# Attention output computed feature-major in a hybrid decoder trunk on eight cores

## The diff under test

The PV product becomes one matmul with `Vaug` (65 columns) stationary and `pt` (up to 512 queries) moving, so its output has 64 features and the denominator row on partitions. At each head's end VectorE takes the reciprocal of the denominator row (one partition, 512 elements), TensorE spreads it over 64 partitions by a matmul with a row of ones, VectorE copies that out and multiplies. The transposes of `att` go. Each head's output lies on 64 partitions of `catA`, so the output projection takes 4 steps of 128 rows and 8 steps of 64 rows per output chunk where it took 8 of 128, with the attention rows of `w_out` loaded as `woutA`.

```diff
+    onesrow = sb.alloc("onesrow", [128, 64], BF16)
...
-        wout = sb.alloc("wout", [128, KC, D], BF16)
+        wout = sb.alloc("wout", [128, 4, D], BF16)
+        woutA = sb.alloc("woutA", [128, 8, D], BF16)
...
-        catT = sb.alloc("catT", [128, 8, NT], BF16)
-        att = sb.alloc("att", [128, 4, 512], BF16)
+        catT = sb.alloc("catT", [128, 4, NT], BF16)
+        catA = sb.alloc("catA", [128, 8, NT], BF16)
+        rb = sb.alloc("rb", [128, NT], BF16)
+        rbc = sb.alloc("rbc", [128, NT], BF16)
...
-                ck_ = lambda k: "catT_u" if k < 4 else ("catT", k - 4)
-                proj_fm(wout, "wout", KC, 0, lambda k: catT[:, k, :], ck_, range(KC), l, evac_y)
+                for oc in range(KC):
+                    bank, bkey = nextB()
+                    for k in range(4):
+                        P.op("pe", lambda e, k=k, oc=oc, bank=bank: e.matmul(
+                            bank[:, :], lhsT=wout[:, k, oc * 128:(oc + 1) * 128], rhs=catT[:, k, :],
+                            start=(k == 0), stop=False), reads=[("wout", 0), "catT_u"], writes=[bkey])
+                    for hh in range(8):
+                        P.op("pe", lambda e, hh=hh, oc=oc, bank=bank: e.matmul(
+                            bank[:, :], lhsT=woutA[0:64, hh, oc * 128:(oc + 1) * 128], rhs=catA[0:64, hh, :],
+                            start=False, stop=(hh == 7)), reads=["woutA", ("catA", hh)], writes=[bkey])
+                    evac_y(oc, bank, bkey)
...
-                ov = ob[:, 0:260].rearrange("p (q c) -> p q c", q=4)
-                for qs in range(n0 // 128, 4):
-                    first = (kb == 0 and qs == 0)
-                    lastmm = (kb == nkb - 1) and (qs == 3)
-                    P.op("pe", lambda e, ptt=ptt, qs=qs, kb=kb, h=h, first=first, lastmm=lastmm, ov=ov: e.matmul(
-                        ov[:, qs, 0:65], lhsT=ptt[:, qs * 128:(qs + 1) * 128], rhs=Vaug[:, kb, h, :],
-                        start=first, stop=lastmm, skip_group_check=True), reads=[("pt", pi), "Vaug"], writes=[okey])
+                P.op("pe", lambda e, ptt=ptt, kb=kb, h=h, n0=n0, ob=ob, nkb=nkb: e.matmul(
+                    ob[0:65, n0:NT], lhsT=Vaug[:, kb, h, :], rhs=ptt[:, n0:NT],
+                    start=(kb == 0), stop=(kb == nkb - 1)), reads=[("pt", pi), "Vaug"], writes=[okey])
                 if kb == nkb - 1:
-                    P.op("dve", lambda e, ov=ov: e.reciprocal(out=rden[:], in_=ov[:, :, 64]), reads=[okey], writes=["rden"])
-                    P.op("dve", lambda e, ov=ov, h=h: e.tensor_tensor(
-                        out=att[:, :, h * 64:(h + 1) * 64], in0=ov[:, :, 0:64], in1=rden[:].unsqueeze(2).to_broadcast([128, 4, 64]),
-                        op=ALU.mult), reads=[okey, "rden"], writes=["att"])
+                    def _recip(e, ob=ob):
+                        with nc.allow_low_precision("1/denominator feeds a bf16 broadcast matmul"):
+                            return e.reciprocal(out=rb[64:65, :], in_=ob[64:65, 0:NT])
+                    P.op("dve", _recip, reads=[okey], writes=["rb"])
+                    bank, bk = nextB()
+                    P.op("pe", lambda e, bank=bank: e.matmul(bank[0:64, :], lhsT=onesrow[64:65, 0:64], rhs=rb[64:65, :],
+                                                             start=True, stop=True), reads=["rb", "onesrow"], writes=[bk])
+                    P.op("dve", lambda e, bank=bank: e.tensor_copy(out=rbc[0:64, :], in_=bank[0:64, :]), reads=[bk], writes=["rbc"])
+                    P.op("dve", lambda e, ob=ob, h=h: e.tensor_tensor(
+                        out=catA[0:64, h, :], in0=ob[0:64, 0:NT], in1=rbc[0:64, :], op=ALU.mult),
+                        reads=[okey, "rbc"], writes=[("catA", h)])
...
-            transposes(att, lambda cc: catT[:, 4 + cc, :], lambda cc: ("catT", cc))
             pend = make_tail(j)
+            pend.pop(0)()
```

More of the change, by code:

```diff
@@ L197, in build @@
     vec = sb.alloc("vec", [128, L, NV], F32)
-    cstf = sb.alloc("cstf", [128, 256], F32)
     identb = sb.alloc("identb", [128, 128], BF16)
@@ L214, in build @@
     base_mark = sb.mark()
+    cstf = sb.alloc("cstf", [128, 256], F32)
     cur = {"hT": hT1, "offload": False}
@@ L254, in build @@
     P.op("dve", lambda e: e.memset(onesC[:], 1.0 / 512), writes=["onesC"])
+    P.op("dve", lambda e: e.memset(onesrow[:], 1.0), writes=["onesrow"])
     P.op("dve", lambda e: e.memset(epsc[:], EPS), writes=["epsc"])
@@ L572, in wloads @@
             if stage == 0:
-                load_w(wout, w_out[l], KC, D, "wout", after=[("qtile", 0), ("kst", 0), ("kst", 1)])
+                load_w(wout, w_out[l][0:512, :], 4, D, "wout", after=[("qtile", 0), ("kst", 0), ("kst", 1)])
+                dma("pool", woutA[0:64, :, :], w_out[l][512:1024, :].rearrange("(h r) c -> r h c", r=64),
+                    [("kst", 0), ("kst", 1)], ["woutA"], "wl%d" % (wq["i"] % 4))
+                wq["i"] += 1
             elif stage == 1:
@@ L593, in transposes @@
                         out=pT[:, qs * 128:(qs + 1) * 128], in_=src[:, qs, cc * 128:(cc + 1) * 128], identity=identb[:]),
-                        reads=["att" if src is att else "otok", "identb"], writes=["pT"])
+                        reads=["otok", "identb"], writes=["pT"])
                 P.op("dve", lambda e, cc=cc: e.tensor_copy(out=dst_of(cc), in_=pT[:, 0:NT]), reads=["pT"], writes=[dkey_of(cc)])
```

## The program it belongs to

```python
def forgetting_attention(q, k, v, log_f):      # (B, S, 8 heads, 64)
    cum = jnp.cumsum(log_f, axis=1).transpose(0, 2, 1)
    for i in range(S // Q_BLOCK):
        logits = jnp.einsum("bqhd,bkhd->bhqk", qb, kb) * scale
        logits = logits + cum[:, :, q0:kl, None] - cum[:, :, None, :kl]
        p = jax.nn.softmax(jnp.where(mask, logits, NEG_INF), axis=-1)
        outs.append(jnp.einsum("bhqk,bkhd->bqhd", p.astype(vb.dtype), vb))
...
    return jnp.concatenate([u, att], axis=-1) @ w_out   # u: 512 conv channels
```

## Baseline

| what | value |
|---|---|
| time, median of 3 executions | 6851.79 us (6551.63 to 6933.7) |
| profiled execution, its own time | 6551.63 us |
| its span (slowest core; cores 6507.1 to 6550.1) | 6550.1 us |
| busy: PE, ACT, DVE, POOL | 5193.1, 2495.0, 1824.4, 1396.6 us |
| granted TensorE clock, mean of this core | 0.838 |
| the same in 1700 to 1900 us (attention, first layer) | 0.74 |
| PV matmuls, both layers (L731) | 8448 of 128x65, 767.1 us busy |
| ten exponentials of 128x512 in a row (L717) | 5.05 us |

### Profiler output for the unedited kernel

One profiled execution on the slowest core, in us unless ns is written; L12 is line 12 of the kernel. 1 busy time (PEld: TensorE's weight loads), 2 busy tenths in 40 slices (PEclk: granted clock), 3 DMA queues, 4 the chain that ended last, 5 costly groups with the idle time before them and its releaser, 6 DMA issues.

```text
span 6550.1 us, 108794 instructions; the slowest of 8 cores (6507.1 to 6550.1 us)
## 1 busy us (share of the span) xinstructions
PE 5193.1 (79%) x36565; PEld 3238.4 (49%) x36784; DVE 1824.4 (28%) x3156; ACT 2495.0 (38%) x5169; POOL 1396.6 (21%) x1509
## 2 busy tenths in 40 slices
PE   6888457888894698998968884578888947899898
PEld 2333223444452577777723332234444425777777
DVE  4222134333324112222142221343333241221222
ACT  2333223556761233333223332235666612332332
POOL 1000123322223122222210001233222231222222
PEclk9999677777776799999979996778777868999999
DMA  3111321211112601001031103212111134110100
GB/s 82 46 46 33 70 45 58 67 55 43 51 39 56 100 27 40 27 27 40 21 84 46 46 33 70 45 58 69 53 52 41 39 71 85 33 33 27 40 27 27
DMA packets 176343, 319.06 MB, mean 49 GB/s; under 512 B 8368, under 2 KB 95248, under 8 KB 174672
## 3 DMA queue, kind: packets, MB, share of 16 engines
q1 hardware_dynamic: 126400, 188.31, 9.7%
q0 software_dynamic: 49408, 123.77, 8.6%
HBM read 275.25 MB, written 93.45 MB: 56 GB/s over the span
## 4 chain that ended last, share of the span: by engine, by line
PE 65%; DMA 9%; DVE 9%; issue 7%; ACT 6%; POOL 3%; another core or an unknown queue 0%; DVEq 0%; ACTq 0%; SPq 0%; POOLq 0%
PE pB L829 14%; PE pB L815 10%; PE pB L707 8%; PE pB L314 7%; PE pB L456 6%; PE pO L731 6%; DVE yr L848 3%; DVE yraw L300 2%; PE pB L406 2%; PE pB L386 2%; PE pB L391 2%; PE pB L417 2%; DMA kst<-Km 2%; DMA wdn<-w_down 1%; ACT pt L717 1%
## 5 line engine op out<-in xcount | busy, mean ns | idle before, releaser
L717 ACT ACTIVATE pt<-pB 128x512 bf16<-128x512 f32 (+3 forms) x2304 | 1164.9, 581 | 846.8 <-PE pO L731 600.2
L707 PE MATMUL pB<-qtile,kst 70*128 70x512 bf16 (+3 forms) x2304 | 1037.2, 464 | 220.3 <-DMA kst<-Kd 217.8
L815 PE MATMUL pB<-h,wup 128*128 128x256 bf16 x8192 | 979.2, 284 | 216.0 <-ACT rtmp L819 182.2
L815 PEld LDWEIGHTS pB<-h,wup 128*128 128x128 bf16 x8192 | 827.1, 101 | 358.3 <-issue 233.1
L829 PE MATMUL pB<-rT,wdn 128*128 128x256 bf16 x8192 | 947.8, 280 | 31.0 <-DMA wdn<-w_down 31.0
L829 PEld LDWEIGHTS pB<-rT,wdn 128*128 128x128 bf16 x8192 | 819.6, 100 | 153.3 <-issue 32.5
L731 PEld LDWEIGHTS pO<-Vaug,pt 128*128 128x128 bf16 x8448 | 574.0, 113 | 612.0 <-issue 446.0
L731 PE MATMUL pO<-Vaug,pt 128*128 128x65 bf16 x8448 | 767.1, 219 | 81.4 <-ACT pt L717 69.6
L819 ACT ACTIVATE rtmp<-pB 128x256 bf16<-128x256 f32 x1024 | 382.6, 383 | 783.5 <-PE pB L815 467.2
L822 POOL TENSOR_TENSOR rT<-rtmp 128x256 bf16<-128x256 bf16 x512 | 312.4, 616 | 1531.4 <-ACT rtmp L819 1409.8
L822 DVE TENSOR_TENSOR rT<-rtmp 128x256 bf16<-128x256 bf16 x512 | 173.7, 344 | 1577.4 <-ACT rtmp L819 1462.7
(11 more groups left out here) (128 smaller groups left out, 4720.8 us busy)
## 6 DMA issues: line engine op xcount, KB each, us to landing
xt<-xT SPq DMA_DIRECT2D x16, 2048.0 KB, 10.3
xa<-xt POOLq DMA_DIRECT2D x16, 2048.0 KB, 7.8
x<-xa SPq DMA_DIRECT2D x32, 1024.0 KB, 5.8
xt<-xb SPq DMA_DIRECT2D x16, 2048.0 KB, 10.1
wup<-w_up POOLq DMA_DIRECT2D x8, 2048.0 KB, 35.4
wdn<-w_down POOLq DMA_DIRECT2D x8, 2048.0 KB, 50.3
xb<-x POOLq DMA_DIRECT2D x16, 1024.0 KB, 6.1
yT<-x POOLq DMA_DIRECT2D x16, 1024.0 KB, 6.0
```

What stands on the lines that cost most here:

```text
L707: P.op("pe", lambda e, bank=bank, ks_=ks_, kb=kb, n0=n0, h=h, diag=diag, qt_=qt_, koff=koff: e.matmul(bank[:, n0:NT], lhsT=ks_[0:70, koff ...
L717: P.op("act", lambda e, bank=bank, ptt=ptt, n0=n0: e.activation(out=ptt[:, n0:NT], in_=bank[:, n0:NT], func=AF.Exp), reads=[bk], writes=[( ...
L815: P.op("pe", lambda e, k=k, fc=fc, bank=bank: e.matmul(bank[:, 0:NT2], lhsT=wup[:, k, fc * 128:(fc + 1) * 128], rhs=h2[:, k, :], start=(k ...
```

## On the chip

Change in run time: +18.6%.

| what | before | after |
|---|---|---|
| time, median of 13 executions each | 6639.83 us (6544.05 to 6933.7) | 8008.94 us (7766.32 to 8241.16) |
| ratio | 1 | 1.1863, 95% interval 1.1843 to 1.1883 |
| profiled execution, its own time | 6551.63 us | 7769.75 us |
| first attention stage | about 785 to 2105 us | about 785 to 2710 us |

In some executions of either kernel the cores of one die, or of both, run some per cent longer at a lower clock, which lifts the medians; the ratio and the times of the experiments leave those out, and a trace is read on a core of the other die where it has such cores. The change costs 18.6%, about 1220 us, and all of it in the two attention stages.

A forecast was written before the change was run, and what follows sets the result against it. It took TensorE's in-order queue to set the attention stages' pace, ScalarE close behind; 160 + 410 + 40 + 60 + 120 - 138 = about 650 us on 6551.63 gave 7200 us, range 6880 to 7560.

The forecast's parts named there:

- the queueing of the reciprocal: At head ends, where the reciprocal queues behind the tail's other VectorE work, TensorE's stop is longer: say 60 us more.
- the projection: Output projection goes from 8 to 12 matmuls per chunk, 512 more in all at 0.234 us: 120 us more.
- The stop from the reciprocal itself: At 128 head ends TensorE stops for a reciprocal of about 3.2 us, two exponentials covering part: about 410 us.
- The steps: Attention steps: nothing won at the high clock, 0.18 us more at the low, perhaps 900 of 2304 steps: about 160 us.
- The broadcasts: At the head ends, 128 matmuls that spread the reciprocal over partitions add 40 us on TensorE.
- the transposes: Attention-output transposes go, with 18.7 us busy and 50.1 us of waits in one layer: 138 us less in two.
- The forecast's way to a faster kernel: Attention stages: reciprocal about 1 us, clock stays high with fewer weight loads, transposes' 138 us gained: about 6480 us.

## Looking back

### Why the prediction was wrong in size

The forecast was slower, 7200 us with a range to 7560; the change made the kernel slower by a factor of 1.1863 (1.1843 to 1.1883), 7769.75 us in the profiled execution against 6551.63. The direction was right and so were the places that the sum named; two of its terms were far too small: the queueing of the reciprocal, sized without a row, and the projection, priced at the wrong level of the clock.

The main cause is that TensorE stops at each of the 128 head ends for the reciprocal, 942.5 us in all, because the matmul that spreads the reciprocal over 64 partitions follows the head's last PV matmul in TensorE's queue. The second is the output projection, which rose from 238.5 to 682.7 us. Together they came about 797 us above their terms (942.5 against 470, 444 against 120). What the sum left out took part of that back: waits for keys from memory fell by 86 us, waits for exponentials by 62, small groups by 66.

- The stop from the reciprocal itself was put at 3.2 us, 410 us in all, from 6 ns for each element on the partition. The reciprocal took 3.355 us, and a stop of nothing else 3.61 us: 128 x 3.61 = 462 us. This held within 13%. The Trainium skill, in "VectorE: DVE Perf Modes", section "First, the fixed hardware budget", calls the reciprocal an iterative divide with a repeat count of 8; the trace agrees in kind: 512 elements cost about 6.5 ns each with the fixed part, where a copy of 512 took 0.683 us in all.
- The queueing of that reciprocal behind other VectorE work was put at 60 us, with no row behind it. It was 942.5 - 462 = 480 us. This is the step that failed most. A part of the previous tile's tail (its norms, projections and memory attention, which are put between the heads) is put in the queues before the last two PV matmuls of the head. In 40 of the 128 stops the reciprocal so stands behind a norm's eight multiplies, in 26 of these with three adds: in one case of the trace 12.7 us of work, for a stop of 17.33 us. With only that order turned, the stops fell to 549.1 us and the time to 7556.96 us. The time fell by less than the stops (the traced core's span by 254 us against 393), because 65 us of new waits for exponentials and 106 us of tail matmuls, slower behind the stops, came in their place, while the steps took 51 us less.
- The projection was put at 120 us, 512 more matmuls at the 0.234 us that one took before, mostly at the high clock. It cost 444 us. The count was right: in the kernel before, 12 matmuls of 128 rows in place of 8 cost 107 us. What failed is the assumption that they all run at the high clock. Right behind a stop of 3.61 us the clock fell to 0.5, and a stream with two of three matmuls of 64 rows never raised it: 42 us at 0.51. With the attention halves packed to 128 rows the same stop stood ahead, the stream took 15.5 us, and the kernel 7302.58 us, 467 less. With 64 rows in the kernel before (a run that counts half of the attention features twice and leaves out the others), where there is no such stop, 13 of 16 streams took about 23 us at the high clock and three 43 us: the two behind transposes with pauses, and one of the 14 behind attention steps, for which no reason is shown. The Trainium skill, in "TensorE: Matmul & The Clock Gate", section "What's actually happening", says that the default state is throttled and that activity releases it. The fall after a stop fits that; 42 us of back-to-back matmuls at the low clock do not follow from it.
- The steps were put at 160 us more, from 0.18 us for each of 900 steps at the low clock. They took 124 us more. A step at the low clock was 0.21 us dearer (0.86 against 0.65), but 775 of the logits matmuls ran there where it had been 1089 of 2304. At the high clock nothing was won, as forecast. That this term came out near is in part luck: it held the number of such steps fixed, and it fell.
- The broadcasts were put at 40 us and took 59; the transposes were put at -138 us and gave 134.
- The forecast's way to a faster kernel, 6480 us, asked for a reciprocal of 1 us and a clock that stays high in the attention stages. The reciprocal took 3.355 us, and the clock over the first attention stage was 0.70 after 0.74 before.

The run with three parts put right (packed rows, the broadcast in the middle of the next head, the projection back in its place) took 6755 us at best, 1015 us less than the changed kernel. It shows that stops and projection are most of the slowdown, and that the new PV matmul is not: the steps took 1267 us against 1249, though with 464 logits matmuls at the low clock in place of 1089, so at equal clocks they would cost more. It still has 350 us of stops and is slower than the kernel before. What was not tried: a kernel without the reciprocal on VectorE, or 64-row projection matmuls moved away from the stop in the changed kernel. What the clock follows is open; only the rows and what stands ahead of the stream (a stop, dense steps, or transposes with pauses) differed.

### What to carry to other kernels

Before a matmul is made to depend on a vector instruction just issued, look at what stands in that engine's queue when the matmul's turn comes: the program order at the boundary sets the stop, here 17 us for an instruction of 3.4. Price a stop with the clock behind it, and matmuls at the level that their own neighbourhood gives, not at the mean of where they stood before. A result that lies on 64 partitions makes each matmul behind it half empty; packing two heads to 128 partitions cost nothing measurable here (684 against 683 ns for a multiply) and gave back 467 us.

### What the runs showed of the hardware

- A reciprocal of 512 values on one partition took 3.355 us on VectorE; the kernel before took that of 128x4, as many values, in 177 ns, and that of 128x2 in 165 ns. What is paid is the length on a partition.
- A projection stream of 96 matmuls, 64 of them with 64 rows, stayed at a granted clock of 0.50 to 0.51 for 42 us or more when it followed on a stop of 3.61 us (128 of 128, over eight cores) or on transposes with pauses (16 of 16). It ran at 0.93 to 1.00 when it followed on attention steps that themselves were at 0.50 to 0.53 (111 of 112). With 128 rows it rose in all cases.
- Attention steps with TensorE busy for 12.00 of 12.00 us stayed at a granted clock of 0.50.
- VectorE multiplied 64 partitions of PSUM by 64 of SBUF into partitions 64 to 127 in 684 ns, as fast as into partitions 0 to 63 (683 ns).
